# Output projection tiles beside the last eight attention heads, with w_out scaled by g1 and four up blocks converted ahead

## The edit

- A tail slot now holds a head and one output tile: tiles 0 to 7 run beside the last block's eight heads, the rest after them. The barrier between the first stage and the output stage is gone. The row of two halo tokens of part 1 becomes the last tile.
- w_out comes as f32 by SyncE's queue in three staging buffers; GpSimd multiplies it by g1 into bf16 during the fifth group's slots. VectorE's product with g1 and GpSimd's sum become one VectorE sum of the matmuls' result and x. ScalarE multiplies x1 by its rstd, in the tail slots too.
- The first eight tiles share PSUM banks 2 and 3; scores keep a ring of three banks and a head's output one bank in the tail as elsewhere. Before, the tail had four and two.
- Of the 11 up blocks of part 0 the first four are converted ahead in half blocks, in slots 21 to 32, and written to wup_s; the other seven are converted in the first and the second pass, and kept in the second. Before, 27 block loads of part 0 converted, now 14.
- v is kept in a ring of 12 tiles and one more instead of 21 tiles, and buffers move.

```diff
 def out_order(part):
-    return list(range(16)) if part == 0 else [16] + list(range(16))
+    return list(range(16)) + [16] * part
 
 
 def out_pairs(part):
-    if part == 0:
-        return [[2 * m, 2 * m + 1] for m in range(8)]
-    return [[0]] + [[1 + 2 * m, 2 + 2 * m] for m in range(8)]
+    return [[2 * m, 2 * m + 1] for m in range(8)] + [[16]] * part
 
 
 OPAIRS = [out_pairs(0), out_pairs(1)]
+WST_USE = (3, 3, 2)
...
+def out_bank(n):
+    return 2 if n < 8 or n % 2 == 0 else 5
+
+
+def tr_banks(pr):
+    return (4, 7) if pr in (5, 7) else (0, 1)
+
+
+def tr_before(pr):
+    return max((p for p in range(pr) if tr_banks(p) == tr_banks(pr)), default=None)
 NPAIR = [8, 9]
 
 
@@ -404,12 +405,21 @@
...
+NCONV = 4
+CONV_LOAD = (21, 24, 25, 26, 27, 28, 29, 30)
+CONV_STORE = (23, 26, 27, 28, 29, 30, 31, 32)
+
+
 def plain_copy(part, n):
-    return part == 1 or n >= 33 or (22 <= n and (n - 22) % 2 == 0)
+    return part == 1 or n >= 22 or n % 11 < NCONV
 
 
 def kept_block(part, n):
-    return part == 0 and ((11 <= n < 22 and (n - 11) % 2 == 0) or (22 <= n < 33 and (n - 22) % 2 == 1))
+    return part == 0 and 11 + NCONV <= n < 22
...
         sq = abf(30, [512])
         wpool = abf(31, [4, 128])
         win = [abf(32, [8, 1024]), abf(48, [8, 1024])]
-        vaug = abf(64, [NV, 4, 192])
+        vaug = abf(64, [13, 4, 192])
         mixT = abf(95.5, [4, 128])
+        conv = [abf(83.5 + 4 * i, [4, 512]) for i in range(3)]
+        conv2 = [abf(83.5 + 4 * i, [2, 1024]) for i in range(3)]
         catP = abf(97, [4, 2050])
         qT = abf(113.25, [4, NQC])
         catA = qT[:, :, 64:2112]
@@ -533,15 +545,15 @@
         hrd = af32(204.8125, [16])
...
+                def out_half(n, half):
+                    s = order[n]
+                    M = 128 if s < 16 else 2
+                    if half == 0:
+                        if n == 0:
+                            pe.wait_ge(g_wo, 8 * (part + 1))
+                            pe.wait_ge(d_qk, q0 + len(QK[part]))
+                            pe.wait_ge(d_u, 20 * part + 20)
+                            pe.wait_ge(a_v, NV_ITEMS[0] * part + NV_ITEMS[part])
+                        elif n <= 8:
+                            pe.wait_ge(d_x1, o0 + n)
+                        elif n == 9:
+                            pe.wait_ge(a_P, s0 + NUNIT)
+                        else:
+                            pe.wait_ge(d_x1, o0 + n - 1)
+                        if s < 16:
+                            pe.wait_ge(d_pcat, m0 + 4 * ((s + 2) // 4 + 1))
+                            pe.wait_ge(d_cat, c0_ + 8 * (s // 4 + 1))
+                        else:
+                            pe.wait_ge(d_hcat, 1)
+                    for kc in range(8):
+                        if kc >= 4:
+                            lhs = catP[:, kc - 4, s * 128:s * 128 + M]
+                        elif s < 16:
+                            lhs = catA[:, kc, s * 128:s * 128 + 128]
+                        else:
+                            lhs = hcat[:, kc, :]
+                        ins = pe.matmul(bank(out_bank(n) + half)[0:M, :], lhsT=lhs,
+                                        rhs=wout[:, kc, half * 512:(half + 1) * 512], start=(kc == 0), stop=(kc == 7))
+                    if half == 1:
+                        ins.then_inc(p_out, 1)
+
+                def transposes2(m):
+                    pr = pair_of(part, m)
+                    pos = OPAIRS[part][pr].index(m)
...
+                        elif tr_before(pr) is not None:
+                            pe.wait_ge(d_evac2, r0_ + tr_before(pr) + 1)
+                        else:
+                            pe.wait_ge(d_cat, c0_ + NBH)
+                            pe.wait_ge(a_P, s0 + NUNIT)
+                            if part == 1:
+                                pe.wait_ge(a_hP, 2)
+                                pe.wait_ge(d_hcat, 1)
+                    pe.wait_ge(a_xn2, o0 + m + 1)
+                    M = 128 if order[m] < 16 else 2
+                    for kc in range(8):
+                        ins = pe.transpose(pT2(pr, kc)[:, pos * 128:pos * 128 + M],
+                                           xn2[m % 4][0:M, kc * 128:(kc + 1) * 128], ident[0:M, 0:M])
+                    ins.then_inc(p_tr2, 1)
...
+                    if tail >= 2:
+                        transposes2(tail - 2)
                     if sl.uv is not None:
                         uv_half(sl.uv, 0)
                     if sl.head is not None:
                         scores(4 * sl.head + 2)
+                    if tail >= 0:
+                        out_half(tail, 0)
                     if sl.uv is not None:
                         uv_half(sl.uv, 1)
                     if sl.head is not None:
                         scores(4 * sl.head + 3)
+                    if tail >= 0:
+                        out_half(tail, 1)
...
-                stage_barrier(pe, 1 + 2 * part)
-
-                o0 = before(NS, part)
-                r0_ = before(NPAIR, part)
-                order = out_order(part)
-                pe.wait_ge(l_wout, 128 * (part + 1))
-                for n in range(NS[part] + 2):
+                for n in range(8, NS[part] + 2):
...
-                        bk = 2 * (n % 2)
-                        if n >= 2:
-                            pe.wait_ge(d_otmp, o0 + n - 1)
...
-                stage_barrier(pe, 2 + 2 * part)
+                        out_half(n, 0)
+                        out_half(n, 1)
+                    if part == 1 and n == 8:
+                        pe.wait_ge(d_cat, c0_ + NBH)
...
 
...
+                    if tail >= 1:
+                        x1_sum(tail - 1)
                     if last.head is not None:
                         den_ln(last.head)
                     if last.qk is not None:
                         head_rstd(last.qk)
+                    if tail >= 1:
+                        x1_ln(tail - 1)
                     if last.head is not None:
                         den_exp(last.head)
+                    if tail >= 1:
+                        x1_rstd(tail - 1)
...
+                    if tail >= 1:
+                        x1_scale(tail - 1)
...
+                for n in range(8, NS[part]):
+                    x1_sum(n)
+                    x1_ln(n)
+                    x1_rstd(n)
+                    x1_scale(n)
...
-                stage_barrier(act, 1 + 2 * part)
...
+                def add_x1(n):
+                    bk = out_bank(n)
+                    M = 128 if out_order(part)[n] < 16 else 2
+                    dve.wait_ge(l_x1[n % 8], 16 * (x1_use[part][n % 8] + n // 8 + 1))
+                    dve.wait_ge(p_out, o0 + n + 1)
+                    dve.tensor_tensor(out=x1[n % 8][0:M, :], in0=ps[0:M, bk * 512:bk * 512 + 1024],
+                                      in1=x1[n % 8][0:M, :], op=ALU.add).then_inc(d_x1, 1)
+
+                def modulate2(pr, kcs):
+                    t0 = 1 + 256 * pr
+                    if 0 in kcs:
+                        dve.wait_ge(p_tr2, o0 + OPAIRS[part][pr][-1] + 1)
+                    for kc in kcs:
+                        ins = dve.tensor_scalar(out=h2T[:, kc, t0:t0 + 256], in0=pT2(pr, kc),
+                                                scalar1=a2[:, kc, b:b + 1], scalar2=sh2[:, kc, b:b + 1],
+                                                op0=ALU.mult, op1=ALU.add)
+                    if 7 in kcs:
+                        ins.then_inc(d_evac2, 1)
...
+                    if tail in (3, 5, 7):
+                        modulate2(tail // 2 - 1, range(4))
                     if sl.head is not None:
                         bias(4 * sl.head + 2)
+                    if tail in (3, 5, 7):
+                        modulate2(tail // 2 - 1, range(4, 8))
...
+                    if 0 <= tail < 8:
+                        add_x1(tail)
...
+
+                for n in range(8, NS[part] + 3):
+                    if n < NS[part]:
+                        add_x1(n)
...
-                stage_barrier(dve, 1 + 2 * part)
...
-                        dve.tensor_tensor(out=otmp[n % 2][0:M, :], in0=ps[0:M, bk * 512:bk * 512 + 1024], in1=g1row[0:M, :],
-                                          op=ALU.mult).then_inc(d_otmp, 1)
...
-                stage_barrier(dve, 2 + 2 * part)
...
+                            halo_columns()
+                        elif m == OPAIRS[part][pr][-1]:
+                            modulate2(pr, range(8))
+                stage_barrier(dve, 1 + part)
...
+                    if part == 0:
+                        for q in range(2 * NCONV):
+                            if CONV_LOAD[q] == si:
+                                if q == 0:
+                                    pool.wait_ge(p_ada, 10)
+                                if q == 1:
+                                    pool.wait_ge(st_gate, 32)
+                                    pool.wait_ge(d_mod, 3)
+                                if q >= 3:
```

(208 more changed lines are left out.)

243 lines of the change are left out of this document (73 added, 170 removed).

## The program it belongs to

```python
    h = rmsnorm(x, norm1_g) * (1 + sc1) + sh1
    proj = jnp.einsum('btd,de->bte', h, w_in)
    q, k, v, u = jnp.split(proj, [ATT_WIDTH, 2 * ATT_WIDTH, 3 * ATT_WIDTH], axis=-1)
    ...
    a = neighborhood_attention(q, k, v, rpb)
    p = multiscale_pool(u, w_pool, pool_scale)
    mixed = jnp.einsum('bte,ed->btd', jnp.concatenate([a, p], axis=-1), w_out)
    x = x + g1 * mixed

    h = rmsnorm(x, norm2_g) * (1 + sc2) + sh2
    up = dwconv3(jnp.einsum('btd,df->btf', h, w_up), conv_w, conv_b)
    gate, val = jnp.split(up, 2, axis=-1)
    y = jnp.einsum('btf,fd->btd', jax.nn.silu(gate) * val, w_down)
    return x + g2 * y
```

## The kernel as it stood

| | before |
|---|---|
| median of three runs | 1825.95 us |
| profiled execution: own time, span | 1817.72 us, 1816.6 us |
| spans of the eight cores | 1798.7 to 1816.6 us |
| busy: PE, DVE, ACT, POOL | 89%, 63%, 54%, 35% |
| chain that ended last: PE, DMA, DVE, ACT, POOL | 68%, 10%, 7%, 4%, 3% |
| output stage, first matmul of part 0 and of part 1 | at 354.4 us and 1248.1 us |
| up projection, first full unit of part 0 and of part 1 | at 434.8 us and 1326.6 us |

### One profiled run, no edit

How to read it: one execution, slowest core, us unless ns; L and a number is a source line. 1 busy time by engine, 2 the same in 40 slices (tenths; PEclk the granted TensorE clock), 3 DMA queues, 4 the chain that set the end, 5 groups by cost and what they waited for, 6 DMA issues and landing times.

```text
span 1816.6 us, 38025 instructions; the slowest of 8 cores (1798.7 to 1816.6 us)
## 1 busy us (share of the span) xinstructions
PE 1613.2 (89%) x11517; PEld 1015.8 (56%) x11678; DVE 1151.8 (63%) x2482; ACT 974.1 (54%) x2058; POOL 643.0 (35%) x644
## 2 busy tenths in 40 slices
PE   0599998796989999999876999987989999999997
PEld 0354444354767777777533544433567777777773
DVE  0356767455867777777623687764678777777771
ACT  1356776575645454545415687765766544445450
POOL 5232201063534434343443211012644343444432
PEclk9999999598999999999988999977989999999999
DMA  9995444997999877556442133268754343334311
GB/s 182 200 192 126 140 143 114 235 247 205 160 173 208 182 189 182 167 165 203 152 155 109 59 137 101 90 155 284 256 166 164 132 146 118 140 132 148 122 66 70
DMA packets 112698, 286.88 MB, mean 158 GB/s; under 512 B 8914, under 2 KB 44914, under 8 KB 112244
## 3 DMA queue, kind: packets, MB, share of 16 engines
q0 software_dynamic: 66144, 129.25, 33.8%
q1 hardware_dynamic: 46356, 155.20, 25.2%
HBM read 284.67 MB, written 55.07 MB: 187 GB/s over the span
## 4 chain that ended last, share of the span: by engine, by line
PE 68%; DMA 10%; DVE 7%; issue 5%; ACT 4%; POOL 3%; another core or an unknown queue 1%; DVEq 1%; ACTq 0%; SPq 0%; POOLq 0%
PE ps L975 30%; PE ps L991 14%; PE ps L744 6%; PE ps L726 6%; DMA s_arena<-w_ada 3%; DMA x<-s_arena 3%; PE ps L801 2%; POOL s_arena L1540 2%; PE ps L777 2%; DVE s_arena L1422 2%; DMA s_arena<-w_up 2%; PE ps L817 2%; PE ps L803 1%; DVE s_arena L1366 1%
## 5 line engine op out<-in xcount | busy, mean ns | idle before, releaser
L975 PE MATMUL ps<-s_arena 128*128 128x258 bf16 x5632 | 680.1, 274 | 14.4 <-DVEq L672 6.1
L975 PEld LDWEIGHTS ps<-s_arena 128*128 128x128 bf16 x5632 | 545.7, 98 | 162.7 <-issue 30.6
L1557 POOL TENSOR_TENSOR s_arena<-s_arena 128x256 bf16<-128x256 f32 x352 | 255.6, 726 | 532.5 <-ACT s_arena L1183 453.0
L1402 DVE SCALAR_TENSOR_TENSOR s_arena<-ps,s_convw,s_arena 128x256 f32<-128x256 f32 x704 | 336.5, 478 | 163.2 <-ACT s_arena L1171 163.2
L1171 ACT ACTIVATE s_arena<-ps,s_convb,s_convw 128x256 f32<-128x256 f32 x352 | 198.7, 564 | 442.5 <-PE ps L975 442.5
L1405 DVE SCALAR_TENSOR_TENSOR s_arena<-ps,s_convw,s_arena 128x256 f32<-128x256 f32 x704 | 340.4, 484 | 73.4
L991 PE MATMUL ps<-s_arena 128*128 128x512 bf16 x1307 | 340.0, 384 | 23.3 <-DVE s_arena L1422 14.4
L991 PEld LDWEIGHTS ps<-s_arena 128*128 128x128 bf16 x1408 | 135.8, 98 | 136.8 <-issue 39.6
L1474 POOL TENSOR_SCALAR s_arena<-s_arena,s_stat 128x1024 bf16<-128x1024 f32 x37 | 105.2, 2844 | 273.7 <-ACT s_stat L1030 273.6
L1175 ACT ACTIVATE s_arena<-ps,s_convb,s_convw 128x256 f32<-128x256 f32 x352 | 195.8, 556 | 0.0
L1067 ACT ACTIVATE s_arena<-ps 128x360 bf16<-128x360 f32 (+3 forms) x256 | 132.2, 527 | 78.3 <-DVE ps L1289 50.7
(11 more groups left out here) (97 smaller groups left out, 1459.7 us busy)
## 6 DMA issues: line engine op xcount, KB each, us to landing
s_arena<-wup_s POOLq DMA_DIRECT2D x61, 1024.0 KB, 6.2
s_arena<-rpbT SPq DMA_DIRECT2D x64, 640.0 KB, 4.8
s_arena<-w_up POOLq DMA_DIRECT2D x27, 1024.0 KB, 19.3
s_arena<-xs SPq DMA_DIRECT2D x37, 512.0 KB, 6.3
s_arena<-xp SPq DMA_DIRECT2D x32, 512.0 KB, 8.8
x<-s_arena SPq DMA_DIRECT2D x32, 512.0 KB, 7.8
s_arena<-x SPq DMA_DIRECT2D x32, 512.0 KB, 5.0
wup_s<-s_arena SPq DMA_DIRECT2D x11, 1024.0 KB, 11.0
```

The lines of the kernel that those rows point to most:

```text
L975: ins = pe.matmul(bank(2 * st_ + which)[:, 0:258], lhsT=wup2[n % 5][:, kc, which * 256 + j % 2 * 128: which * 256 + j % 2 * 128 + 128], rh ...
L1402: dve.scalar_tensor_tensor(out=buf, in0=bank(2 * st_ + w)[:, 0:256], scalar=cw[:, ch, 0:1], in1=buf, op0=ALU.mult, op1=ALU.add).then_inc(d ...
L1557: pool.tensor_tensor(out=G[:, G_SLOT[k], :], in0=cv[st_], in1=sg[st_], op=ALU.mult).then_inc(g_G, 1)
```

## Measured

Faster: a run takes 0.83% less time than it did.

The changed kernel takes 0.9917 of the time of the kernel before on the same chip, 95% interval 0.9893 to 0.9941: 1810.58 us against 1825.75 us in the median, 15 us faster where 39 us were forecast. The time lies inside the range of 1760 to 1815 us, near its upper end. The profiled execution took 1809.72 us, that of the kernel before 1817.72 us.

The account below looks back on a forecast made before the run. Output steps were taken as bound by VectorE's product and GpSimd's sum, remaining tiles by PE's 4 us. Gains of 23 (prompts), 16 (samples) and 4 us less 4 us lost make 39 us: 1787 us, between 1760 and 1815.

Parts of the forecast that it names:

- 4 us lost beside the heads: Third and fourth blocks' heads: the conversion's loads, moved there, can delay bias tables, 4 us lost.
- 4 us gained in the up projection: Start of the up projection: converted blocks take away cast loads, for which PE waited only 5.5 us; 4 us gained.
- GpSimd's sum sets the pace of the output stage: Output stage before: VectorE's product (1.2 us), then GpSimd's sum (2.35 us), not PE, end each of 17 steps.
- A head with a tile takes 7.3 us: Last block's heads: 7.3 us for a head with a tile against 5 before; 8 x 2.3 adds 18 us.
- 40 and 44 us behind the heads: Eight or nine tiles left after the heads, at PE's 4 us, with some 8 us of drain.
- The four terms: Whole kernel: prompts gain 23 us, samples 16, up projection 4; delayed bias tables lose 4; sum 39 us.
- The way to the other side: Tail slots may take 12.5 us through shared banks and ACT's square waiting: 83 us more, 1870 us; slower's chance 0.10.

## Looking back

### Why the prediction had the direction right and the size wrong

The main cause of the small gain, and the largest that a run shows: four up blocks are converted ahead, chiefly beside the prompts' second block of eight heads, and their loads fill the DMA engines, so that the bias tables of these heads come late. The block took 66.8 us instead of 56.2. With the conversion alone put back as it was, it took 56.2 us again, and the kernel 0.9877 of the time before instead of 0.9917; on one chip it took 1797.1 us, against 1805.75 us for the changed kernel with nothing but the queue that stores the blocks moved.

In the traces the terms of the prediction came to 10 us where it had 39. Of the 29 us between, 12 are the conversion's, 14 those of the tiles behind the heads, and 3 those of the heads with a tile.

- **What the conversion ahead costs and saves.** The prediction set 4 us lost beside the heads against 4 us gained in the up projection. This step failed: 10.6 us were lost and nothing was gained, 451.3 us of up projection before and 452.7 after, with PE still waiting 4.5 us for a block. The prediction had read that PE waited only 5.5 us there, so it knew that little could be won; it didn't weigh what a DMA share that goes from 0.53 to 1.02 does to the transfers already there. (It had the loads beside the third and fourth blocks of heads; they ran beside the end of the first and the second.) A table that lands in 5.3 us in the median, and 9.8 us at most, without the conversion took up to 23.5 us with it. With the stores moved from SyncE's queue to GpSimd's, so that no table is issued behind a conversion, one still took 24.8 us, the block 64.5 us and the kernel 0.9927: it is the load, and the order is worth some 2 us. The Trainium skill, "DMA: Bandwidth & Descriptors", section "Queues, rings and completion order", says that each DMA engine goes round between the queues that have work for it, a packet at a time; the trace agrees, in so far as a table from SyncE's queue landed late while GpSimd's loads ran.
- **GpSimd's sum sets the pace of the output stage.** The prediction said that VectorE's product with g1 and GpSimd's sum, and not PE, end each step there. This step failed too. In the kernel before PE took a tile of 128 rows every 3.9 us and stood 3.3 us ahead of 248 of the prompts' matmuls, 2.9 of them for the barrier; VectorE's product and GpSimd's sum, 1.2 and 2.35 us, kept up with it. With the sum gone and all tiles behind the heads a tile took 3.9 us again. That kernel's last block with its tiles still fell from 120.2 to 111.2 us and from 120.9 to 117.1 us, but at the ends of the stage: PE's waits ahead of the transposes fell from 12.0 to 3.6 us (prompts) and from 6.4 to 3.5 us (samples), and its waits of 2.9 and 2.6 us at the barrier went away. No run shows what the folded g1 is worth alone. The prediction took the tiles that remain at PE's 4 us, so its sum did not suffer.
- **A head with a tile takes 7.3 us.** The mean was 7.8 us: plain slots took 6.8 to 7.1 us, those with scale and shift 8.35 and the first one 10.2, together 54.4 us for seven, 20.4 more than before, where 2.3 each would be 16. The prediction added up the work of the engines; the order on ScalarE counts as well. With a tile's square, logarithm and exp behind the next head's second exp, the slots with scale and shift took 6.9 us, and the two stretches fell by 3.8 and 5.4 us. A ring of waits would explain it: from a tile's second half on PE over VectorE's sum and ScalarE's square to the exp that frees the bank for the next scores. But the plain slots stayed at 6.8 to 7.2 us in that kernel, so the ring is not shown.
- **40 and 44 us behind the heads.** This term was too small: the trace has 46 and 52 us. Tiles at 3.9 us and a drain of some 8 us behind the last one came as forecast. Not foreseen was a wait in the middle: in each part PE stood 4.1 and 4.5 us ahead of the transposes of one tile, since VectorE scales and shifts the pair of tiles 6 and 7, which frees their bank, only behind its sum of tile 10. In the stretch behind that wait the granted clock was 0.70 and 0.59, and one tile's matmuls took 5.1 and 5.9 us instead of 3.6. Together that is 5.6 and 6.8 us. No run took this wait away alone; in the kernel with all tiles behind the heads, where the banks of the transposes alternate, PE waited ahead of them only for ScalarE.
- **The sum.** The four terms measured 15.0 + 7.2 - 10.6 - 1.4 = 10 us in the traces (23 + 16 - 4 + 4 = 39 forecast); the two profiled executions lie 8 us apart, the runs 15 us in the median. That the time lies inside the range is owed to the range's width. The way to the other side, slots of 12.5 us, did not come about: no slot behind the first came above 8.6 us.

PE's groups in the output stage of the kernel before, prompts, 354 to 435 us, matmuls and then transposes:

```profile
L944 PE MATMUL ps<-s_arena 128*128 128x512 bf16 x248 | 58.3, 386 | 3.3 <-DVEq L672 2.9
...
L957 PE MATMUL ps<-s_ident,s_arena 128*128 128x128 bf16 x128 | 10.6, 230 | 12.0 <-ACT s_arena L1160 12.0
```

The waits behind the 4.1 and 4.5 us in the changed kernel, first prompts, 386 to 434 us, then samples, 1262 to 1320 us, each with the stretch behind it (busy us of PE, PEld, DVE, ACT and POOL, then granted clock, DMA share, GB/s):

```profile
PE ps L917 <- DVE s_arena L1382: 4.1, 1, 4.1
```

```profile
404.10:409.80 5.70, 5.69 (x27) 2.68 (x27) 0.00 (x0) 0.42 (x1) 0.00 (x0) 0.70 1.00 327
```

```profile
PE ps L917 <- DVE s_arena L1382: 4.5, 1, 4.5
```

```profile
1283.00:1289.60 6.60, 6.60 (x26) 3.01 (x27) 0.00 (x0) 0.04 (x1) 0.00 (x0) 0.59 0.98 378
```

### What to carry to other kernels

Work moved to a half-idle stretch of the DMA queues must leave room for the transfers that the compute there waits for: look at the share with the load added, and at the time to landing of what is already in flight, and first ask whether the place it is taken from waits for it at all. When two chains are put side by side, add up not only each engine's work but look at the order on each engine: here a square, a logarithm and an exp, 1.7 us together, cost 3.8 and 5.4 us where they stood ahead of a short chain that PE waits for. A relay of two engines sets the pace only if it is longer than the bottleneck's own time for a step: before pricing it out, read the idle time ahead of the bottleneck's groups, here 3.3 us in a stage of 81.

### What the hardware showed

- A plain transfer of 640 KB, 5.3 us in the median without the conversion, took up to 23.5 us beside converting loads, and 24.8 us with their stores on GpSimd's queue as well.
- TensorE's granted clock in the last block of heads was 0.50 before (320 to 351 us) and 0.55 with the tiles behind, so mostly at 1.2 GHz, and 0.97 with a tile beside each head: the denser slots ran near 2.4 GHz.
- Behind a wait of 4.1 us the granted clock was 0.70 over the next 5.7 us, and 0.59 over 6.6 us behind one of 4.5 us; one tile's matmuls took 5.1 and 5.9 us there, and 3.6 us elsewhere in the stage.
